# Hybrid decoder block on 8 cores: last value store in three parts, loads in another order, output banks waited for one by one

## The edit

The last values are stored in three parts, each after its own evictions, in place of one store at the end (and the final count of that semaphore grows by two). In both attention stages F and q of the unit after next are loaded ahead of the K and V chunk instead of behind it; the first q of tile 1 is asked for one unit earlier. At the start of the second stage q and F come first, the second K and V chunk waits for two ff groups, and the stage begins at ff group 6 instead of 4. Output projection: tiles 1 to 3 take their four banks in the order 0, 5, 7, 1; tile 3 waits for each bank by itself, tile 1 waits for tile 0's sum only at the fourth group, and instead of all of the gating part only for its sum of squares and its products. GpSimd loads the weights k0 and k1 after another quarter of x, and the first ff pieces of each pass after earlier steps of the norm's sums.

```diff
--- before.py
+++ after.py
@@ -463,7 +463,7 @@
         early_parts.setdefault(8 + k, []).append(("u%d" % (k // 8), k % 8))
     for k in range(8):
         early_parts.setdefault(24 + k, []).append(("z0", k))
-    M_LEAD, M_TAIL = 4, 216
+    M_LEAD, M_TAIL = 6, 216
     m_steps = [[] for _ in range(M_LEAD)] + spread(first[4] - first[2], M_TAIL - 1 - M_LEAD) + [[] for _ in range(32 * NFG - M_TAIL + 1)]
     NO_STEPS = [[] for _ in range(32 * NFG)]
     PS_S, PS_O, PS_M = ((0, 1, 4), (0, 1)), (5, 7), 6
@@ -488,7 +488,7 @@
         return ks.get(n, (n,))
 
     def op_banks(tt):
-        return (1, 3, 4) if tt == 0 else (0, 1, 5, 7)
+        return (1, 3, 4) if tt == 0 else (0, 5, 7, 1)
 
 
     def ev_x1(t):
@@ -617,20 +617,24 @@
                 for i in range(first[2 * st], first[2 * st + 2]):
                     q, h, n = items[i][0], items[i][1], items[i][2]
                     u = unit_of(i)
+                    if n == n_of[q] - 1 and u + 2 < 16 * (st + 1):
+                        q2, h2 = (u + 2) // NH, (u + 2) % NH
+                        e.wait_ge(s_PV, i + 1)
+                        if u >= NH:
+                            load_F(q2, h2)
+                        if q2 == 1 and h2 == 4:
+                            e.wait_ge(s_kst[1], 16 * (NT + 1))
+                        if q2 >= 1 and u + 2 >= NH + 2:
+                            load_q(q2, h2)
+                    if n == n_of[q] - 1 and u in (NH - 3, NH - 2):
+                        e.wait_ge(s_PV, i + 1)
+                        e.wait_ge(s_kst[0], 16 * (NT + 1))
+                        load_q(1, u - NH + 3)
                     if n == n_of[q] - 1 or items[i + 1][4] != items[i][4]:
                         if c + 3 < len(chunks):
                             e.wait_ge(s_PV, i + 1)
                             load_kv(*chunks[c + 3])
                         c += 1
-                    if n == n_of[q] - 1 and u + 2 < 16 * (st + 1):
-                        q2, h2 = (u + 2) // NH, (u + 2) % NH
-                        e.wait_ge(s_PV, i + 1)
-                        if u >= NH:
-                            load_F(q2, h2)
-                        if q2 == 1 and h2 in (0, 4):
-                            e.wait_ge(s_kst[h2 // 4], 16 * (NT + 1))
-                        if q2 >= 1:
-                            load_q(q2, h2)
                     if (q, h, n) in ((1, 2, 0), (3, 1, 1)):
                         store_mTa(q - 1)
                     yield
@@ -659,7 +663,7 @@
             load_F(1, 1)
             e.wait_ge(s_kst[0], 16 * NT)
             e.wait_ge(s_kst[1], 16 * NT)
-            e.wait_ge(s_vst, 16 * NT)
+            e.wait_ge(s_vst, 16 * (NT + 2))
             load_kv(0, 2, 0)
             att = attention_steps(0)
             for n in range(32):
@@ -734,13 +738,14 @@
             e.wait_ge(s_kst[0], 16 * (NT + 3))
             e.wait_ge(s_kst[1], 16 * (NT + 3))
             e.wait_ge(s_mst, 16 * NCH)
+            load_q(2, 0)
+            load_F(2, 0)
             load_kv(2, 0, 0)
-            load_F(2, 0)
-            load_q(2, 0)
+            e.wait_ge(s_g, g_f1(0, 0, 1) + 1)
             load_kv(2, 0, 1)
+            load_q(2, 1)
+            load_F(2, 1)
             load_kv(2, 0, 2)
-            load_F(2, 1)
-            load_q(2, 1)
             att = attention_steps(1)
             for un in range(32 * NFG):
                 for _ in m_steps[un]:
@@ -1042,10 +1047,10 @@
                 j = k_of(t, i) % 2
                 if i % 2 == 0:
                     e.wait_ge(s_wo[slot_of[p]], 16 * loads_through[p])
-                if i >= len(banks):
+                if i >= len(banks) or t == 3:
                     e.wait_ge(s_opa, 16 * t + i - len(banks) + 1)
-                elif t == 3:
-                    e.wait_ge(s_opa, 16 * 3)
+                if t == 1 and i == 3:
+                    e.wait_ge(s_opa, 16)
                 bank = ps[banks[i % len(banks)]]
                 for c in range(NH):
                     e.matmul(bank[:], lhsT=wring[slot_of[p]][:, c, j * 128:(j + 1) * 128], rhs=mTa[t][:, c, :], start=(c == 0), stop=False)
@@ -1086,11 +1091,10 @@
                 outproj(0, k)
                 gating_steps(NCH - 1, k)
             e.wait_ge(s_evA, n_by["A"])
-            gmlp_done(e)
+            e.wait_ge(s_gl, NCH)
+            e.wait_ge(s_gm, N_GM)
             e.wait_ge(s_mT[1], 32)
             for k in range(16):
-                if k == 0:
-                    e.wait_ge(s_opa, 16)
                 outproj(1, k)
                 if k == 3:
                     norm_sum(0)
@@ -1232,6 +1236,13 @@
                 e.activation(out=(vst0 if oi == 0 else vst)[:, h0:h0 + heads, b, :], in_=ps[use_bank[n]][:, 0:heads * 128].rearrange("p (h d) -> p h d", d=128),
                              func=AF.Copy, scale=Rcol[:, oi, b:b + 1] if oi < NCH else 1.0).then_inc(s_evA, 1)
 
+            def store_last_v(pi):
+                e.wait_ge(s_evA, use_cnt[use_no["v", NT - 1, pi, 3]])
+                h0, heads = V_HEADS[pi]
+                tt = ORDER[NT - 1]
+                e.dma_start(out=Vs[h0:h0 + heads, :, tt % NCH, tt // NCH, :].rearrange("h p x -> p h x"),
+                            in_=vst[:, h0:h0 + heads, :, :].rearrange("p h b d -> p h (b d)")).then_inc(s_vst, 16)
+
             def store_v(oi):
                 e.wait_ge(s_evA, use_cnt[use_no["v", oi, 1, 3]])
                 tt = ORDER[oi]
@@ -1293,10 +1304,12 @@
                             if kind == "v" and oi >= 2 and 2 <= k < 10:
                                 x_square(oi + 1, k - 2)
                             k += 1
+                        if oi == NT - 1:
+                            store_last_v(pi)
                     if oi == 0:
                         for pr in range(8):
                             x_square(1, pr)
-                    if kind != "f":
+                    if kind == "v":
                         store_v(oi)
                     if oi == 0:
                         x_rsqrt(1)
@@ -2005,7 +2018,7 @@
 
             for pi, i in [(0, i) for i in range(4)] + [(pi, i) for i in range(4) for pi in (2, 1)]:
                     e.dma_start(out=Wv[pi][:, 4 * i:4 * i + 4, :], in_=w_v_d[pi][:, 4 * i:4 * i + 4, :]).then_inc(s_wv[pi][i], 16)
-            e.wait_ge(s_x[1], 32)
+            e.wait_ge(s_x[2], 32)
             load_w("k0")
             load_w("k1")
             add_squares(2)
@@ -2042,9 +2055,8 @@
                 norm_add(0, k)
             for k in range(1, 16):
                 norm_add(1, k)
-                if k == 12:
-                    load_ff(OUTS)
-            load_ff(OUTS + 1)
+                if k in (10, 12):
+                    load_ff(OUTS + (k - 10) // 2)
             for p in range(NP):
                 if p == 0:
                     att = attention_steps(1)
@@ -2054,9 +2066,8 @@
                         norm_add(4, k)
                     for k in range(1, 16):
                         norm_add(5, k)
-                        if k == 12:
-                            load_ff(PIECES + OUTS)
-                    load_ff(PIECES + OUTS + 1)
+                        if k in (10, 12):
+                            load_ff(PIECES + OUTS + (k - 10) // 2)
                     load_ff(PIECES + OUTS + 2)
                 for fg in range(NFG):
                     for n in range(32):
```

## The computation

```python
D_MODEL, BATCH, SEQ, HEAD_DIM, CHUNK = 2048, 4, 4096, 128, 128
D_ATTN = D_GMLP = 1024      # 8 heads each
D_FF = 8192
h = rmsnorm(x, norm_mix_g)
z = h @ w_in                # q, k, v (1024 each), 8 gate logits, zu, zv (1024 each)
log_f = log_sigmoid(z_f + b_f);  F = cumsum(log_f)
attn = softmax(q k^T / sqrt(128) + F[t] - F[s], causal) v
gm = gelu(zu) * (tril(w_s) @ layernorm(gelu(zv)) + b_s)      # in chunks of 128 positions
merged = concat(rmsnorm(attn), rmsnorm(gm))
x = x + merged @ w_out
x = x + relu(rmsnorm(x) @ w_ff1)**2 @ w_ff2
return rmsnorm(x, norm_final_g)
```

## The kernel as it stood

| | |
|---|---|
| Time, three runs | 3163.65, 3170.2, 3520.14 us (median 3170.2) |
| Profiled execution | 3179.16 us, its span 3177.1 us (slowest of 8 cores, 3153.2 to 3177.1) |
| TensorE matmul busy | 3104.8 us, 98% |
| VectorE, ScalarE, GpSimd busy | 44%, 28%, 32% |
| Chain that ended last | PE 92%, DMA 4%, DVE 2%, issue 1%, ACT 1% |
| Granted TensorE clock, mean | 0.990 on the slowest core |

### One profiled run, no edit

The page is one execution under the profiler, slowest core; times in us unless marked ns, Lnnn a source line. Parts: engine busy times, 40 slices in busy tenths (PEclk is TensorE's granted clock), DMA queues, the critical chain, the costliest instruction groups (busy, mean ns, idle before and its releaser), DMA issues.

```text
span 3177.1 us, 46939 instructions; the slowest of 8 cores (3153.2 to 3177.1 us)
## 1 busy us (share of the span) xinstructions
PE 3104.8 (98%) x15265; PEld 1484.4 (47%) x15265; DVE 1404.3 (44%) x2308; ACT 893.9 (28%) x1431; POOL 1018.4 (32%) x1046
## 2 busy tenths in 40 slices
PE   7999999999999999999999999999999999999998
PEld 4555555444444344444444444443444444444445
DVE  4313234763455365656656565435232232233225
ACT  3231303662322234343444434131101000100103
POOL 1342401680003356656555665142200000000005
PEclk9999999999999999999999999999999999999999
DMA  9677445662134555555555544645654344434443
GB/s 206 163 162 166 107 96 105 137 130 59 41 127 173 126 106 101 99 104 103 109 101 101 104 93 88 140 101 197 138 115 77 72 77 80 78 72 77 80 78 122
DMA packets 97354, 350.25 MB, mean 110 GB/s; under 512 B 9952, under 2 KB 36704, under 8 KB 67168
## 3 DMA queue, kind: packets, MB, share of 16 engines
q0 software_dynamic: 25728, 163.62, 29.9%
q1 hardware_dynamic: 51456, 163.71, 18.5%
q10 hardware_dynamic: 19936, 19.92, 1.8%
HBM read 466.73 MB, written 52.49 MB: 163 GB/s over the span
## 4 chain that ended last, share of the span: by engine, by line
PE 92%; DMA 4%; DVE 2%; issue 1%; ACT 1%; SPq 0%; POOL 0%; DVEq 0%; POOLq 0%; ACTq 0%
PE ps L1146 27%; PE ps L1165 27%; PE ps L863 13%; PE ps L816 5%; PE ps L872 3%; PE ps L942 3%; PE ps L930 3%; PE ps L1051 3%; PE ps L1053 3%; PE ps L836 1%; DMA Vs<-vst 1%; DMA Q<-QTs 1%; DMA wring<-w_ff 1%; DMA xq<-x_ext 1%; DVE X L1802 1%
## 5 line engine op out<-in xcount | busy, mean ns | idle before, releaser
L1146 PE MATMUL ps<-h2T,wring 128*128 128x512 bf16 x4096 | 929.4, 380 | 4.8 <-DMA wring<-w_ff 4.8
L1165 PE MATMUL ps<-aT,wringb 128*128 128x512 bf16 (+1 forms) x4224 | 923.9, 373 | 0.3 <-DVE X L1824 0.3
L1165 PEld LDWEIGHTS ps<-aT,wringb 128*128 128x128 bf16 x4224 | 411.9, 98 | 465.2 <-issue 3.5
L1146 PEld LDWEIGHTS ps<-h2T,wring 128*128 128x128 bf16 x4096 | 401.3, 98 | 484.0 <-issue 14.2
L1960 POOL TENSOR_TENSOR accm<-accm,Pm 128x512 f32<-128x512 f32 (+3 forms) x416 | 436.6, 1050 | 208.5 <-ACT Pm L1328 185.1
L1824 DVE TENSOR_TENSOR X<-X,ps 128x512 f32<-128x512 f32 (+1 forms) x528 | 347.2, 668 | 316.9 <-PE ps L1165 316.7
L863 PE MATMUL ps<-hT,W 128*128 128x512 bf16 x2048 | 482.7, 381 | 0.1
L1328 ACT ACTIVATE Pm<-Tm,NEGF 128x512 bf16<-128x512 f32 x448 | 302.7, 676 | 501.8 <-DVE Tm L1582 271.9
L1582 DVE SCALAR_TENSOR_TENSOR Tm<-ps,Fm 128x512 f32<-128x512 f32 x448 | 283.3, 633 | 299.4 <-PE ps L930 262.9
L1448 ACT ACTIVATE aT<-ps 128x512 bf16<-128x512 f32 x256 | 152.2, 594 | 856.9 <-DVE ps L1818 856.3
L1818 DVE SCALAR_TENSOR_TENSOR ps<-ps,R 128x512 f32<-128x512 f32 x256 | 178.8, 698 | 449.0 <-PE ps L1146 447.6
(11 more groups left out here) (173 smaller groups left out, 2186.5 us busy)
## 6 DMA issues: line engine op xcount, KB each, us to landing
wring<-w_ff POOLq DMA_DIRECT2D x64, 1024.0 KB, 9.1
wringb<-w_ff POOLq DMA_DIRECT2D x64, 1024.0 KB, 9.0
wring<-w_out_b SPq DMA_DIRECT2D x26, 1024.0 KB, 5.1
xq<-x_ext SPq DMA_DIRECT2D x16, 1024.0 KB, 15.2
xq<-x_own SPq DMA_DIRECT2D x16, 1024.0 KB, 8.9
X<-x_own SPq DMA_DIRECT2D x16, 1024.0 KB, 13.2
KVm<-KTs SPq DMA_DIRECT2D x56, 256.0 KB, 4.5
KVm<-Vs SPq DMA_DIRECT2D x56, 256.0 KB, 5.8
```

Source lines behind the costliest of these rows:

```text
L1146: ins = e.matmul(ps[PS_FF[m_f1(p, fg, n) % 3]][:], lhsT=wring[slot_of[piece]][:, c, j * 128:(j + 1) * 128], rhs=h2T[hf][:, c, :], start=(i ...
L1165: ins = e.matmul(ps[PS_FF[m % 3]][:, a:z], lhsT=wring2[slot_of[piece]][:, c, j * 128:(j + 1) * 128], rhs=aT[:, hf, c, a:z], start=(c == 0) ...
```

## Forecast, written ahead of the run

TensorE, busy for 98% of the span, was taken as the bound. Terms of 7 + 4 + 6 + 8 + 6 = 31 us at most, counted at about 60%, 18 us, from 3170 us, gave 3151 us, between 3137 and 3167.

## On the chip

Run time went down by 0.53%.

The kernel takes 3149 to 3152 us in its undisturbed executions, against 3164 to 3170 us before; the ratio is 0.9947, with a 95% interval of 0.9931 to 0.9963, so about 16.8 us less.

What follows compares the result with a forecast made beforehand.

Steps and rivals of the forecast that it cites:

- The pause before tile 1's output groups: Before 1005 us TensorE waits for gating's last products; asking only for the banks saves 3.5 us plus 3 us slow matmuls.
- The store in three parts: Values' last store, issued at 485.3 us, delays K and V; TensorE's 4.4 us wait should go, plus 3 us slow matmuls.
- Q loaded ahead of K and V: In the attention loads, loading Q first should take most of the 3.7 us waited for Q; 4 in the sum.
- The start of the second stage and the second pass: Second attention stage's first loads: later start and earlier ff pieces save 5 to 8 us; second pass's ff piece, up to 6.
- The waits for w_out pieces: In the second pass, TensorE's waits for these pieces were expected to stay, with no gain counted.
- The cut from 31 to 18 us: About 60% of the summed gain counted, as earlier TensorE meets transfers starting no earlier and each wait was taken as wholly removed.
- The way to a slower kernel: Second attention stage, started later in fewer groups, falls behind its loads and pauses return longer: 3180 us; slower chance 0.01.

## Afterwards

### Why the prediction was right in its total, wrong in one step and too large in another

The forecast was 3151 us between 3137 and 3167, within 2% of before. The change measured a ratio of 0.9947 (0.9931 to 0.9963), with undisturbed executions of 3149 to 3152 us. In what follows, "mean span" is the mean time of a core at full clock over all executions of a kernel. The main cause is that TensorE, which bounds the kernel at 98% busy, no longer pauses between the output groups of tiles 0 and 1: with the changed bank and gating waits alone the stretch from the first output group of tile 0 to the first ff matmul fell from a mean of 122.1 to 116.3 us (116.2 to 116.6 by core), and the mean span of a core by 5.9 of the 13.4 us that the whole change takes off. The ff pieces and k weights loaded at their new times gave 3.4 us alone, the attention loads in their new order 2.9, the store in three parts 0.3.

- **The pause before tile 1's output groups, put at 6 us: right in size, and in half of its mechanism.** The trace of before has a gap of 3.45 us there, on every core, and behind it, on core 4, 8 matmuls in 3.46 us that otherwise take 1.73. The stretch lost 5.9 us. The prediction put this gap down to gating's last products alone, though the row it read names X, a sum of tile 0, as what TensorE waited for. Two waits closed this door. Putting back only the wait for the whole gating part brought 4 us back, putting back only the wait for all of tile 0's sums brought 5 us back: VectorE works on both in turn, and its last sum started 0.3 us after the last scaled product (core 6, with the sum wait put back). The change had to loosen both.
- **The store in three parts, put at 7 us (a wait of 4.4 us and slow matmuls behind it): wrong.** This is the step that failed. The wait for K and V did vanish in the kernel with the store alone, from a mean of 3.4 us to 0. But the stage took 212.8 us against 213.1 and the mean span fell by 0.3 us, not 7. With the store put back in one piece in the kernel after, the mean span was 3145.9 us against 3145.6: nothing shows from this side either. The prediction counted the wait, and the slow matmuls behind it, as time to be gained. In the one profile of the store alone the waits for Q, which was still issued behind F, K and V, had a mean of 5.0 us where before had 2.4, so the waits for K, V and Q together fell only from 5.8 to 5.0 us. That fits a wait handed on to the next late transfer, but it is argued and not shown: without any change to the stage's loads other executions had means of 3.1 and 4.3 us for Q.
- **Q loaded ahead of K and V, put at most of 3.7 us (counted as 4 in the sum): right.** With the attention loads alone no core waited for Q, the stage took 4.7 us less in the profiled execution, and the mean span fell by 2.9 us. Q landed in a median of 4.7 to 6.1 us by core, against 8.1 to 9.4 us in the old order of before. The Trainium skill, in its page "DMA: Bandwidth & Descriptors", section "Queues, rings and completion order", has each DMA engine take the descriptors of a ring in ring order, though a later one may finish its write before an earlier one. The landing times agree with that; the runs here do not show the order inside an engine.
- **The start of the second stage and the second pass, put at 8 + 6 us: too large.** The earlier ff pieces, run together with the later k weights, took 3.4 us off the time from the first ff matmul to that of the second pass (1199.2 to 1195.8 us). The later start by two ff groups, in the kernel with the attention loads alone, took nothing off it that shows: 1199.6 us. The size was read from core 2, the slowest core of one execution, which spent 1077.5 us from the first ff matmul to the first output group of tile 2, where the cores without such waits spent 1070.2. A wait that one core has in one execution is not a wait of the kernel's.
- **The waits for w_out pieces were expected to stay, and stayed:** 5.8 to 10.5 us on the cores read before, 7.0 to 8.4 us after on the four at full clock.
- **The cut from 31 to 18 us.** That the total came out is partly luck: the cut covered the two terms that were too large (7 us for a store that gave 0.3, and 14 us where 3.4 came), while the cut had been meant for all of them alike. The other two terms, 6 and 4 us, gave 5.9 and 2.9.
- **The way to a slower kernel, a second stage that falls behind its loads (3180 us), did not happen.** From the first ff matmul to that of the second pass the four cores at full clock took 1194.6 to 1196.6 us, against a mean of 1199.2 before.

The time is that of the slowest of eight cores, and it fell by more (16.8 us) than the mean span (13.4 us). Cores differ less after the change: the standard deviation of their spans is 2.2 us instead of 5.3, which fits that most of the transfer waits that went had fallen on some cores and not on others. This also fits how little each part alone moved the time of the slowest core: the attention loads alone had a ratio of 0.9998 (0.9963 to 1.0033), while their mean span fell by 2.9 us. That some core was always held up at one of the places left as they were is argued from this, not shown.

What stays open: the bank waits alone also took 2.1 us off the time from the first ff matmul to that of the second pass (1197.1 against 1199.2 us). At most 0.9 us of it is tile 3's first output group, for which TensorE waited 0.94 us for a sum of tile 2 on every core of before, a wait that the prediction has no term for and that no core had there once tile 3 waited for each bank by itself. The rest was not taken apart, and the k weights' later load was run only together with the ff pieces; the stretch up to the last value matmul, which it could act on, took 0.7 to 1.5 us less than in the one profile of before in every run, with it or without it.

### What to carry to other kernels

When a store, a chunk and a small operand go through the same stage, look at all of their waits and not at the longest one: taking away the wait behind the store alone gained 0.3 us, and putting the small operand that opens a unit ahead of the large chunks gained 2.9 us. The chunks were not waited for longer by it (a mean of 2.0 us against 3.4). Before a wait is counted as gain, look at whether a second wait ends within a microsecond of it, and loosen both or neither. On eight cores, size a term by all cores of the trace and not by the slowest, and judge a small change by stretches between fixed matmuls.

### What the runs showed that was not expected

A gap of TensorE of 3.45 us cost a mean of 5.9 us in its stretch: with the waits loosened the stretch takes 116.2 us, before it took 121.4 us on core 4 and 122.6 us on core 2. Behind the gap, on core 4 of the kernel before, 8 matmuls took 3.46 us instead of 1.73 (0.43 us each instead of 0.22), which is the lower of its two clock levels; on core 2, behind nearly the same gap (3.5 us), 16 were slow or partly so (3.57 and 2.84 us for 8 each). So a pause of a few microseconds costs half as much again or nearly double, and by how much differs from core to core. The mean granted clock from 1000 to 1066 us reads 0.98 on the one and 0.95 on the other.
